# One core, two networks: the start of the first shift's product, of the first norm and of GpSimd's first low part rearranged

## The chip, the cores and the metric

The kernel runs on one core of a Trainium2 chip. The metric is the device time in microseconds (us) of one execution; lower is better. The kernel before took 3178.88 us (median of 3 runs, 3177.70 to 3180.43).

## The reference

Two networks run on 512 tokens of width 1024. What matters here is the start of the first one: a vector `c` is turned into shifts, scales and gates by large matrices, and the first sublayer is an RMS norm with scale and shift, followed by a SwiGLU.

```python
def rmsnorm(x, g):
    inv = lax.rsqrt(jnp.mean(xf * xf, axis=-1, keepdims=True) + EPS)
    return (xf * inv) * g
def sublayer_input(x, g, mod_j):
    shift, scale, gate = mod_j[:, 0], mod_j[:, 1], mod_j[:, 2]
    h = rmsnorm(x, g) * (1 + scale[:, None, :]) + shift[:, None, :]
    return h, (1 + gate)[:, None, :]
c_act = jax.nn.silu(c)                       # c is 1 x 1024
for layer in range(DEPTH):
    mod = (c_act @ mod_w[layer] + mod_b[layer]).reshape(B, N_SUB, 3, D_MODEL)
    h, g = sublayer_input(x, norm_g[layer, 0], mod[:, 0])
    x = x + MACARON_W * g * swiglu(h, ffn_w_gu[layer, 0], ffn_w_down[layer, 0])
    ...
```

## The kernel before

Activations lie transposed, features on the partitions and tokens along the free axis; every large product is done as three TensorE products of a high and a low part of both sides. Weights come as panels of 1 MB: a DMA fills `raw`, ScalarE casts `w_high`, and VectorE (for a few panels GpSimd) subtracts to make `w_low`. For the first norm, `f0`, the matrices of shift (part 0) and scale (part 1) come as four panels each, `first_mods[0..3]` and `[4..7]`, every panel holding 2 x 128 rows of `c`. VectorE sums the weighted rows of each part into `first_acc[part]`, and TensorE adds up the partitions with a column of ones (`first_turn`) into eight columns of PSUM. VectorE adds the bias (`biased`), forms `gain_in`, and then `apply` makes the scaled rows, whose high and low parts TensorE's first product (`first_products`, L806) waits for. The norm's factors, one for each token, are made in two halves of 256 tokens: mean, square root on ScalarE, one Newton step, four diagonal matrices, and a product with ones that spreads them over the partitions.

Of the kernel before, what the change touches and what calls it, by code (L numbers as in the profile page):

```python
# [9 lines left out]
ALU = mybir.AluOpType  # L10
ACT = mybir.ActivationFunctionType
AX = mybir.AxisListType

P = 128
# [41 lines left out]
def build(nc, t, out):  # L56
    S, D = t["x"].shape[1:]
    KD = D // P
    NT = S // P
# [7 lines left out]
    EPS = 1e-6  # L67
    HT = NT // 2
# [6 lines left out]
    with ExitStack() as ctx:  # L75
# [21 lines left out]
        ident = sb("ident", [P, P])  # L97
        ones = sb("ones", [P, P])
# [5 lines left out]
        inv = sb("inv", [P, S])  # L104
# [12 lines left out]
        psum = ctx.enter_context(nc.psum_tensor("psum", [P, 8, 512], F32))  # L117
# [3 lines left out]
        s_high, s_taken, s_square, s_act = (sem(n) for n in ("w_high_cast", "psum_taken", "normed_act", "activated"))  # L121
        s_low, s_gemv, s_norm, s_vec = (sem(n) for n in ("w_low_left", "mod_summed", "normed_dve", "vector_done"))
# [11 lines left out]
        def at(*step):  # L134

            return steps.get(step, (None, 0)) if counting[0] else steps[step]
# [30 lines left out]
        def v(name, i=0, n=1):  # L167
            return vec[:, col[name] + i:col[name] + i + n]
# [121 lines left out]
        first_mods = [a[:, i, :, :].rearrange("p k s -> p (k s)")[:, j * 2 * D:(j + 1) * 2 * D] for a in (h_plain, y_plain) for i in range(2) for j in range(2)]  # L290
        for i in range(len(panels)):
            entries.append(("w", i))
            n = KD + len(entries) - 1 - i
# [59 lines left out]
        def norm_bank(name, h):  # L353
            return pair_of(name, 3) + h
# [23 lines left out]
        row_sums, row_squares = small[:, 64:64 + NT], tiles(10 * S, NT, D)  # L378
        first_acc = [mod_acc[:, :], tiles(20 * S, D)]
        stats = [small[:, 80:96], small[:, 60:76]]  # L380
# [241 lines left out]
        def tensor(q):  # L622
            e = q.engine
# [5 lines left out]
            def take_pair():  # L629
                b = only[0]  # L630
                if b is None:
                    b = 2 * (turn_of[0] % 4)
                    turn_of[0] += 1
                for bank in (b, b + 1):
                    wait_free(bank)
                return b

            def wait_free(bank):
                for step in free[bank]:
                    q.wait_ge(*at(*step))  # L640
# [94 lines left out]

            def first_turn(part):
                b = base_of["mod", 0, 0, part] = take_pair()
                q.wait_ge(*at("first_sum", part))
                for j in range(KD):
                    m = e.matmul(psum[:, b, j:j + 1], first_acc[part][:, j * P:(j + 1) * P], ones[:, 0:1], start=True, stop=True)  # L740
                m.then_inc(*q.up(s_sums, "mod_turned", 0, 0, part))
                free_pair(b, ("mod", 0, 0, part))

# [27 lines left out]
            def broadcast(name, h):  # L771
                b = norm_bank(name, h)
                n = 2 if name == "h0" else 1
                q.wait_ge(*at("norm_diag", name, h, n - 1))
                for which in range(n):
                    m = e.matmul(psum[:, b, which * S // 2:(which + 1) * S // 2], ones[:, :], spread_from[which][:, HALF[h]], start=True, stop=True)
                m.then_inc(*q.up(s_sums, "norm_spread", name, h))
                free[b] = [("normed", name, h)]
# [561 lines left out]
            for j in range(KD):  # L1340
                if j % 2 == 0:
                    b = base_of["x_turned", j] = take_pair()
                for n in range(NT):
                    m = e.transpose(psum[:, b + j % 2, n * P:(n + 1) * P], x_rows[:, n, j * P:(j + 1) * P], ident[:, :])
# [5 lines left out]
            base_of["passage", "f0"] = 0  # L1350
            first_turn(0)
            for h in range(2):
                b = norm_bank("f0", h)
                wait_free(b)
                broadcast("f0", h)
            only[0] = 0
            first_turn(1)
            only[0] = None
# [14 lines left out]
        def scalar(q):  # L1373
            e = q.engine
# [46 lines left out]
            def spread(name, h):  # L1421
                for which in range(2 if name == "h0" else 1):
                    mean, root = (stats[which][:, 4 * i + HT * h:4 * i + HT * (h + 1)] for i in range(2))
                    q.wait_ge(*at("norm_mean", name, h, which))
                    e.activation(root, mean, ACT.Sqrt).then_inc(*q.up(s_square, "norm_root", name, h, which))
# [468 lines left out]
            q.wait_ge(*at("vec_turned"))  # L1894
            e.copy(vec[:, KD:n_vec], psum[:, base_of.get("vec", 0), 0:n_vec - KD]).then_inc(*q.up(s_act, "vec"))
            load_sqrt("f0")
            for h in range(2):
                spread("f0", h)
            for i, a in enumerate((neg_tri, neg_ones)):
                e.copy(neg_parts[:, i, :], a).then_inc(*q.up(s_act, "neg_parts"))  # L1900
            split_to(0)
# [11 lines left out]
        def vector(q):  # L1913
            e = q.engine
            stream, late = [0], [None]

            def first_sums(part, kp):
                q.wait_ge(*at("first_mods", part * KD // 2 + kp))
                q.wait_ge(*at("c_act"))
                acc = first_acc[part]  # L1920
                for k in range(2):
                    w, c = first_mods[part * KD // 2 + kp][:, k * D:(k + 1) * D], v("c_act", 2 * kp + k)
                    if kp == 0 and k == 0:
                        m = e.tensor_scalar(acc, w, c, None, ALU.mult)
                    else:
                        q.wait_ge(*q.newest)
                        m = e.scalar_tensor_tensor(acc, w, c, acc, ALU.mult, ALU.add)
                    m.then_inc(*q.up(s_gemv, "first_sum", part))
# [84 lines left out]
            def spread(name, h):  # L2013
                b = norm_bank(name, h)
                q.wait_ge(*(at("row_square", NT - 1) if name == "f0" else at("gathered", name, h)))
                for which in range(2 if name == "h0" else 1):
                    mean, root, y2 = (stats[which][:, 4 * i + HT * h:4 * i + HT * (h + 1)] for i in range(3))
                    sums = row_sums[:, HT * h:HT * (h + 1)] if name == "f0" else psum[:, b, which * HT:(which + 1) * HT]
                    if which:

                        r = stats[0][:, 4 + HT * h:4 + HT * (h + 1)]
                        e.tensor_tensor(y2, r, r, ALU.mult).then_inc(*q.up(s_norm))
                        q.wait_ge(*q.newest)
                        e.tensor_tensor(mean, sums, y2, ALU.mult).then_inc(*q.up(s_norm))
                        q.wait_ge(*q.newest)
                        sums = mean
                    e.tensor_scalar(mean, sums, 1.0 / D, EPS, ALU.mult, ALU.add).then_inc(*q.up(s_norm, "norm_mean", name, h, which))
                    q.wait_ge(*at("norm_root", name, h, which))
                    newton(mean, root, y2)
                    q.wait_ge(*at("past", "consts", "POOL"))  # L2030
                    for n in range(HT):
                        o = (HT * h + n) * P
                        m = e.tensor_scalar(spread_from[which][:, o:o + P], ident[:, :], root[:, n:n + 1], None, ALU.mult)
                    m.then_inc(*q.up(s_norm, "norm_diag", name, h, which))

            def result(h):

# [590 lines left out]


            for part in range(2):  # L2630
                for kp in range(KD // 2):
                    first_sums(part, kp)
                    if (part, kp) == (1, 0):
                        biased(0, 0, 0)
                        for h in range(2):
                            spread("f0", h)
            split_to(0)
            biased(0, 0, 1)
            gains("f0")
# [11 lines left out]
        def gpsimd(q):  # L2651
# [3 lines left out]
            def split_to(i):  # L2655
                for m, kind, x in entries_to(stream, i):
                    if kind == "w" and panels[x][2] == "POOL":
                        n = sum(p[1] for p in panels[x][1])
                        q.wait_ge(*at("w_high", x))
                        e.tensor_tensor(w_low[raw_at[m]][:, :n], raw[raw_at[m]][:, :n], w_high[x % NW][:, :n].bitcast(F32), ALU.subtract).then_inc(  # L2660
                            *q.up(s_plow, "w_low", x))
# [15 lines left out]
            def ffn(stage):  # L2677
                for row, nk in ROWS_OF_FF:
                    for c0 in range(row, row + nk, 2):
                        if c0:  # L2680
                            take((stage, "gate", c0))
                            take((stage, "up", c0))
                        else:
                            first_products(stage)
                            q.mark("past", (stage, "area"), "POOL")
                    project_back(stage, row, AFTER[stage] if row + nk == FF // P else None)
# [175 lines left out]
            q.mark("past", "consts", "POOL")  # L2862
            q.mark("past", ("norm", "f0"), "POOL")
            split_to(0)
            ffn("f0")
            stick_breaking()
            ffn("f1")
# [245 lines left out]
```

## Time and profile before

| | us |
|---|---|
| median of 3 runs | 3178.88 (3177.70 to 3180.43) |
| the profiled execution's own time | 3177.87 |
| its span | 3175.8 |
| TensorE matmuls busy | 3082.1 (97% of the span) |
| VectorE busy | 1710.9 (54%) |
| ScalarE busy | 1190.4 (37%) |
| GpSimd busy | 250.2 (8%) |
| start of the first matmul of the first product (L806) | 46.64 |
| end of VectorE's last sum for part 1 | 38.36 |

All times inside the kernel are counted from the span's start. TensorE is the engine that is busy nearly throughout, so the span is its work and its gaps; the largest gaps lie ahead of 46.64 us.

### The profile page before, as it was taken

To read this page: it belongs to the slowest core of one execution; us is meant where nothing else is said; L and a number is where in the kernel's file an instruction comes from. 1 tells how busy PE (TensorE), PEld (TensorE's weight loads), DVE (VectorE), ACT (ScalarE), POOL (GpSimd) and SP (SyncE) were. 2 spreads that over 40 slices of the span, in tenths; PEclk is the share of its full clock that TensorE was granted. 3 is DMA by queue.
4 is the path that set the end of the run, shared out by engine and by line. 5 is a ranking of instruction groups with operands and counts; after the bars stand their busy time and mean duration, and the time that the engine had idled before them with its cause. 6 is when DMAs were issued, how large, how long until landed. Compare 5 with 4: busy or idle time off the path is not lost.

```text
span 3175.8 us, 38815 instructions
## 1 busy us (share of the span) xinstructions
PE 3082.1 (97%) x16353; PEld 2592.5 (82%) x16353; DVE 1710.9 (54%) x2370; ACT 1190.4 (37%) x1574; POOL 250.2 (8%) x324
## 2 busy tenths in 40 slices
PE   6999999999999999999999999899999999999998
PEld 5888898888888988888788888778777897777788
DVE  6555553345554653426763332668864356976434
ACT  3222246542222322324742222335573233457422
POOL 0000011110000000000110000012120001212000
PEclk8999999999999999999999999899999999999999
DMA  6555521124555353323132322142322324232222
GB/s 234 177 170 197 172 93 54 54 67 147 185 185 186 112 169 131 99 87 110 51 109 93 102 97 83 54 123 78 100 74 76 106 70 123 77 90 80 80 93 73
DMA packets 290150, 354.23 MB, mean 112 GB/s; under 512 B 10506, under 2 KB 264250, under 8 KB 289978
## 3 DMA queue, kind: packets, MB, share of 16 engines
q1 hardware_dynamic: 289978, 351.76, 34.2%
q8 instruction: 130, 2.13, 0.3%
q14 instruction: 42, 0.34, 0.0%
HBM read 336.52 MB, written 2.10 MB: 107 GB/s over the span
## 4 chain that ended last, share of the span: by engine, by line
PE 85%; DVE 9%; ACT 3%; DMA 1%; issue 1%; POOL 1%; SPq 1%; DVEq 0%; ACTq 0%; POOLq 0%
PE psum L689 52%; PE psum L1236 8%; PE psum L848 6%; PE psum L806 3%; PE psum L1327 3%; PE psum L710 2%; DVE w_low L1951 1%; PE psum L946 1%; PE psum L730 1%; PE psum L1175 1%; DVE psum L2100 1%; PE psum L1154 1%; PE psum L655 1%; DVE h_low L2110 1%; PE psum L802 1%
## 5 line engine op out<-in xcount | busy, mean ns | idle before, releaser
L689 PE MATMUL psum<-h_high,w_high 128*128 128x512 f32 (+1 forms) x1936 | 758.0, 392 | 6.7 <-DVE w_low L1951 5.8
L689 PE MATMUL psum<-h_high,w_low 128*128 128x512 f32 (+1 forms) x1936 | 754.4, 390 | 0.0
L689 PE MATMUL psum<-h_low,w_high 128*128 128x512 f32 (+1 forms) x1936 | 754.3, 390 | 0.0
L1951 DVE TENSOR_TENSOR w_low<-raw,w_high 128x2048 fp32r<-128x2048 f32 (+3 forms) x246 | 547.2, 2235 | 309.4 <-ACT w_high L1385 309.4
L1385 ACT CAST w_high<-raw 128x2048 fp32r<-128x2048 f32 (+4 forms) x254 | 464.7, 1843 | 580.3 <-DMA raw<-in_ffn_w_gu 235.7
L689 PEld LDWEIGHTS psum<-h_high,w_high 128*128 128x128 f32 (+1 forms) x1936 | 362.9, 187 | 87.5 <-issue 9.5
L689 PEld LDWEIGHTS psum<-h_high,w_low 128*128 128x128 f32 (+1 forms) x1936 | 362.8, 187 | 76.9
L689 PEld LDWEIGHTS psum<-h_low,w_high 128*128 128x128 f32 (+1 forms) x1936 | 362.9, 187 | 75.8 <-issue 1.0
L2223 DVE TENSOR_TENSOR area<-area,psum 128x512 f32<-128x512 f32 x88 | 60.2, 684 | 337.5 <-PE psum L689 329.2
L689 PE MATMUL psum<-y_high,w_high 128*128 128x512 f32 x592 | 232.9, 393 | 7.2 <-DVE y_low L2137 3.4
L689 PE MATMUL psum<-y_high,w_low 128*128 128x512 f32 x592 | 231.4, 391 | 0.0
L689 PE MATMUL psum<-y_low,w_high 128*128 128x512 f32 x592 | 231.2, 390 | 0.0
L1454 ACT CAST y_high<-area 128x512 fp32r<-128x512 f32 x102 | 62.7, 620 | 431.7 <-DVE area L2223 400.5
L2142 DVE SCALAR_TENSOR_TENSOR xT<-psum,gain_out,xT 128x512 f32<-128x512 f32 (+1 forms) x156 | 90.7, 623 | 199.8 <-PE psum L689 160.5
L1236 PE MATMUL psum<-h_high,w_high 128*128 128x512 f32 x464 | 186.1, 401 | 0.7 <-ACT area L1766 0.7
L1236 PE MATMUL psum<-h_high,w_low 128*128 128x512 f32 x464 | 181.5, 391 | 0.0
L1236 PE MATMUL psum<-h_low,w_high 128*128 128x512 f32 x464 | 181.2, 391 | 0.0
L2660 POOL TENSOR_TENSOR w_low<-raw,w_high 128x2048 fp32r<-128x2048 f32 x8 | 38.3, 4783 | 1800.2 <-ACT w_high L1385 1800.2
L1968 DVE SCALAR_TENSOR_TENSOR mod_acc<-raw,vec,mod_acc 128x1024 f32<-128x1024 f32 x112 | 143.9, 1285 | 62.3 <-DMA raw<-in_mod_w 57.1
L806 PE MATMUL psum<-h_high,w_high 128*128 128x256 f32 x448 | 132.4, 296 | 10.4 <-DVE h_low L2110 4.6
L848 PE MATMUL psum<-y_high,w_high 128*128 128x256 f32 x480 | 138.9, 289 | 1.3 <-DVE w_low L1951 1.2
L689 PEld LDWEIGHTS psum<-y_high,w_high 128*128 128x128 f32 x592 | 111.6, 189 | 31.9 <-ACT y_high L1454 3.7
(326 smaller groups left out, 5171.7 us busy)
## 6 DMA issues: line engine op xcount, KB each, us to landing
raw<-in_ffn_w_gu SPq DMA_DIRECT2D x88, 1024.0 KB, 5.9
raw<-in_mod_w SPq DMA_DIRECT2D x64, 1024.0 KB, 5.0
raw<-in_w_in SPq DMA_DIRECT2D x64, 1024.0 KB, 5.3
raw<-in_ffn_w_down SPq DMA_DIRECT2D x32, 1024.0 KB, 7.5
raw<-in_ffn_w_down SPq DMA_DIRECT2D x16, 768.0 KB, 4.9
raw<-in_sb_w_qkv SPq DMA_DIRECT2D x12, 1024.0 KB, 5.2
raw<-in_lru_w_in SPq DMA_DIRECT2D x10, 1024.0 KB, 5.2
raw<-in_w_out SPq DMA_DIRECT2D x8, 1024.0 KB, 5.2
```

The lines of the kernel that those rows point to most:

```text
L689: mm = e.matmul(psum[0:width, base + m, :], wv[a][:, at_k, c0:c0 + width], X[b][:, k, :], start=(at_k == 0 and (a, b) == (0, 0)), stop=(at ...
L710: mm = e.matmul(psum[:, base + m, :], wv[a][:, at_k, m * P:(m + 1) * P], X[b][:, k, :], start=(at_k == 0 and (a, b) == COMBOS[0]), stop=(a ...
L806: mm = e.matmul(psum[:, base + m, HALF[h]], wv[a][:, k, m * P:(m + 1) * P], H[b][:, k, HALF[h]], start=first, stop=last)
L848: mm = e.matmul(psum[:, bank, m * S // 2:(m + 1) * S // 2], wv[a][:, at_k, m * P:(m + 1) * P], X[b][:, k, HALF[h]], start=(at_k == 0 and ( ...
L1236: mm = e.matmul(psum[:, bank, :], wv[a][:, k, m * P:(m + 1) * P], H[b][:, k, :], start=first, stop=last)
L1327: mm = e.matmul(psum[:, base + m, :], wv[x][:, k, m * P:(m + 1) * P], Y[y][:, k, :], start=(k == k0 and (x, y) == (0, 0)), stop=(k == k1 - ...
L1385: e.copy(w_high[x % NW][:, :n], raw[raw_at[m]][:, :n]).then_inc(*q.up(s_high, "w_high", x))
L1454: e.copy(Y[0][:, k, :], src).then_inc(*q.up(s_act, "y_high", stage, j))
L1951: e.tensor_tensor(w_low[raw_at[m]][:, :n], raw[raw_at[m]][:, :n], w_high[x % NW][:, :n].bitcast(F32), ALU.subtract).then_inc(*q.up(s_low, ...
L1968: g = e.scalar_tensor_tensor(mod_acc[:, :], w, c, mod_acc[:, :], ALU.mult, ALU.add)
L2142: return e.scalar_tensor_tensor(dst, src, gain_out[:, j:j + 1], dst, ALU.mult, ALU.add)
L2223: e.tensor_tensor(ffn_gated[n % 4], ffn_silu[n % 4], taken_product(up)[:, m, :], ALU.mult).then_inc(*q.up(s_vec, "gated", stage, n))
```

## The change

Three things are changed. TensorE multiplies the panel `first_mods[4]` (the first of part 1; the change's short name calls it that of the shift, in the code it is the scale) with `c_act` itself and keeps the sum in the PSUM columns that `first_turn(1)` then adds `first_acc[1]` to; VectorE sums only the other three panels, and the norm's products with ones are placed between the two. The norm's factors of all four token tiles are made in one pass (`first_spread`), with one square root on ScalarE. GpSimd waits for `gain_in` of `f0` before its first `w_low`.

```diff
--- before.py
+++ after.py
@@ -735,9 +735,20 @@
 
             def first_turn(part):
                 b = base_of["mod", 0, 0, part] = take_pair()
+                if part:
+
+                    q.wait_ge(*at("first_mods", KD // 2))
+                    q.wait_ge(*at("c_act"))
+                    for k in range(2):
+                        for j in range(KD):
+                            e.matmul(psum[:, b, j:j + 1], first_mods[KD // 2][:, k * D + j * P:k * D + (j + 1) * P], v("c_act", k), start=(k, j) == (0, 0), stop=False,
+                                     skip_group_check=True)
+                    for h in range(2):
+                        broadcast("f0", h)
                 q.wait_ge(*at("first_sum", part))
                 for j in range(KD):
-                    m = e.matmul(psum[:, b, j:j + 1], first_acc[part][:, j * P:(j + 1) * P], ones[:, 0:1], start=True, stop=True)
+                    m = e.matmul(psum[:, b, j:j + 1], first_acc[part][:, j * P:(j + 1) * P], ones[:, 0:1], start=part == 0, stop=True,
+                                 skip_group_check=True)
                 m.then_inc(*q.up(s_sums, "mod_turned", 0, 0, part))
                 free_pair(b, ("mod", 0, 0, part))
 
@@ -1350,9 +1361,7 @@
             base_of["passage", "f0"] = 0
             first_turn(0)
             for h in range(2):
-                b = norm_bank("f0", h)
-                wait_free(b)
-                broadcast("f0", h)
+                wait_free(norm_bank("f0", h))
             only[0] = 0
             first_turn(1)
             only[0] = None
@@ -1894,8 +1903,9 @@
             q.wait_ge(*at("vec_turned"))
             e.copy(vec[:, KD:n_vec], psum[:, base_of.get("vec", 0), 0:n_vec - KD]).then_inc(*q.up(s_act, "vec"))
             load_sqrt("f0")
-            for h in range(2):
-                spread("f0", h)
+            mean, root = (stats[0][:, 4 * i:4 * i + NT] for i in range(2))
+            q.wait_ge(*at("norm_mean", "f0", 0, 0))
+            e.activation(root, mean, ACT.Sqrt).then_inc(*q.up(s_square, "norm_root", "f0", 0, 0))
             for i, a in enumerate((neg_tri, neg_ones)):
                 e.copy(neg_parts[:, i, :], a).then_inc(*q.up(s_act, "neg_parts"))
             split_to(0)
@@ -1920,7 +1930,7 @@
                 acc = first_acc[part]
                 for k in range(2):
                     w, c = first_mods[part * KD // 2 + kp][:, k * D:(k + 1) * D], v("c_act", 2 * kp + k)
-                    if kp == 0 and k == 0:
+                    if kp == part and k == 0:
                         m = e.tensor_scalar(acc, w, c, None, ALU.mult)
                     else:
                         q.wait_ge(*q.newest)
@@ -2032,6 +2042,19 @@
                         o = (HT * h + n) * P
                         m = e.tensor_scalar(spread_from[which][:, o:o + P], ident[:, :], root[:, n:n + 1], None, ALU.mult)
                     m.then_inc(*q.up(s_norm, "norm_diag", name, h, which))
+
+            def first_spread():
+
+                mean, root, y2 = (stats[0][:, 4 * i:4 * i + NT] for i in range(3))
+                q.wait_ge(*at("row_square", NT - 1))
+                e.tensor_scalar(mean, row_sums, 1.0 / D, EPS, ALU.mult, ALU.add).then_inc(*q.up(s_norm, "norm_mean", "f0", 0, 0))
+                q.wait_ge(*at("norm_root", "f0", 0, 0))
+                newton(mean, root, y2)
+                q.wait_ge(*at("past", "consts", "POOL"))
+                for h in range(2):
+                    for n in range(HT * h, HT * (h + 1)):
+                        m = e.tensor_scalar(inv[:, n * P:(n + 1) * P], ident[:, :], root[:, n:n + 1], None, ALU.mult)
+                    m.then_inc(*q.up(s_norm, "norm_diag", "f0", h, 0))
 
             def result(h):
 
@@ -2628,12 +2651,11 @@
 
 
             for part in range(2):
-                for kp in range(KD // 2):
+                for kp in range(part, KD // 2):
                     first_sums(part, kp)
-                    if (part, kp) == (1, 0):
+                    if (part, kp) == (0, KD // 2 - 1):
                         biased(0, 0, 0)
-                        for h in range(2):
-                            spread("f0", h)
+                        first_spread()
             split_to(0)
             biased(0, 0, 1)
             gains("f0")
@@ -2862,6 +2884,7 @@
             q.mark("past", "consts", "POOL")
             q.mark("past", ("norm", "f0"), "POOL")
             split_to(0)
+            q.wait_ge(*at("gain", "f0"))
             ffn("f0")
             stick_breaking()
             ffn("f1")
```

## Rows read from the trace of the kernel before

**Rows 1.** Timeline of VectorE, 23 to 39 us: start, duration, engine, line, operation, count.

```profile
23.35 0.75 DVE L1924 TENSOR_SCALAR area<-y_plain,vec 128x1024 f32<-128x1024 f32 x1 [1.48 <-DMA y_plain<-in_mod_w]
...
28.12 0.48 DVE L2033 TENSOR_SCALAR inv<-ident,small 128x128 f32<-128x128 f32 x2
...
30.34 8.02 DVE L1927 SCALAR_TENSOR_TENSOR area<-y_plain,vec,area 128x1024 f32<-128x1024 f32 x6
```

**Rows 2.** The same timeline, TensorE, GpSimd and VectorE, 38 to 45 us.

```profile
38.51 3.55 PE L740 MATMUL psum<-ones,area 128*128 128x1 f32 x16 [7.00 <-DVE area L1927]
39.05 5.88 POOL L2660 TENSOR_TENSOR w_low<-raw,w_high 128x2048 fp32r<-128x2048 f32 x1 [37.27 <-ACT w_high L1385]
42.09 0.17 DVE L1939 TENSOR_TENSOR mod<-psum,vec 128x8 f32<-128x8 f32 x1 [1.53 <-PE psum L740]
42.37 2.58 DVE L1990 SCALAR_TENSOR_TENSOR gain_in<-mod,vec 128x8 f32<-128x8 f32 x1
```

**Rows 3.** One window, 60 to 80 us: busy time by engine, clock, DMA share, GB/s.

```profile
60.00:80.00 20.00, 20.00 (x134) 18.46 (x134) 8.64 (x8) 6.69 (x7) 0.00 (x0) 1.00 0.45 158
```

## The prediction

> The change acts only ahead of the first product, which starts at 46.64 us. There one chain sets the end: the norm's factors, VectorE's sums of the scale, TensorE's turn of them, the bias, the gain, the first scaled rows. Behind it TensorE has no gap [rows 3], so what the chain loses the kernel should lose.
>
> Three terms. First, the factors. Two diagonals take 0.48 us and end at 28.60; the sums begin at 30.34 only because the second half repeats the pass [rows 1]. With all four diagonals in a row they begin near 29.2: 1.1 us. Second, the sums. Six take 8.02 us, 1.34 each; now the first is the plain multiply of 0.75 [rows 1], so 7.4: 0.6 us. The panel taken from VectorE was summed while it waited for the tables anyway, so that work itself was hidden. Third, the gain. It took 2.58 us for eight columns and ended with GpSimd's subtraction (39.05 plus 5.88), while the bias sum, which reads PSUM, took 0.17 beside it [rows 2]: GpSimd held it up. With GpSimd behind it, it takes about 0.17: 2.4 us. Together 4.1 us, first product near 42.5.
>
> What is added is hidden: TensorE's 32 extra instructions at 0.22 us [rows 2] run from about 25.3 to 32.4, the two spreads of 1.2 us each end near 34.8, and the sums are ready near 36.6. GpSimd's low part now ends near 45.6, while the second panel is wanted near 49. The scaled rows have a PSUM operand like the bias sum, so GpSimd should not hold them. TensorE's slow clock at the start of the products could give or take half a microsecond.
>
> The strongest way to the other side: GpSimd, now beside the scaled and low rows, holds them as it held the gain, so that the first product starts no earlier and the second panel waits for its low part, at about 3180 us.
>
> I predict 3174.8 us, range 3172.3 to 3177.6; faster by over 0.2% (below 3172.5) 0.08, within 0.2% 0.88, slower 0.04.

## The result, and the profile after

The changed kernel took 3172.28 us (median of 15 runs, 3170.87 to 3175.81), the kernel before 3179.21 us (15 runs, 3176.59 to 3185.87) beside it: ratio 0.9978, 95% interval 0.9971 to 0.9985, so 6.9 us less (4.8 to 9.2). Timed once more later in the same way, the same two kernels gave 3175.20 us (11 runs) and 3179.74 us (21 runs): ratio 0.9985 (0.9976 to 0.9994), 4.5 us less (1.9 to 7.6). The forecast was 4.1 us less, at 3174.8 us.

| | before | after |
|---|---|---|
| profiled execution's own time | 3177.87 | 3171.80 |
| its span | 3175.8 | 3170.0 |
| start of the first product | 46.64 | 41.34 |
| from there to the end of the span | 3129.2 | 3128.7 |

The two traces differ by 5.3 us when the first product starts, and by 0.5 us more behind it. This is the timeline of the changed kernel from 24 to 42 us, several engines, cut to what answers to [rows 1] and [rows 2] and to TensorE's new work:

```profile
24.33 0.41 ACT L1904 COPY vec<-psum 128x296 f32<-128x296 f32 x1
24.84 0.17 DVE L1949 TENSOR_TENSOR mod<-psum,vec 128x8 f32<-128x8 f32 x1 [3.20 <-ACT vec L1904]
27.25 0.88 DVE L2056 TENSOR_SCALAR inv<-ident,small 128x128 f32<-128x128 f32 x4
28.04 0.75 DVE L1934 TENSOR_SCALAR area<-y_plain,vec 128x1024 f32<-128x1024 f32 x1
28.82 6.71 DVE L1937 SCALAR_TENSOR_TENSOR area<-y_plain,vec,area 128x1024 f32<-128x1024 f32 x5
...
23.56 6.51 PE L744 MATMUL psum<-vec,y_plain 128*128 128x1 f32 x32
29.94 2.05 PE L787 MATMUL psum<-inv,ones 128*128 128x256 f32 x4
35.59 3.58 PE L750 MATMUL psum<-ones,area 128*128 128x1 f32 x16 [3.60 <-DVE area L1937]
...
39.48 0.17 DVE L2000 SCALAR_TENSOR_TENSOR gain_in<-mod,vec 128x8 f32<-128x8 f32 x1
39.73 4.55 POOL L2682 TENSOR_TENSOR w_low<-raw,w_high 128x2048 fp32r<-128x2048 f32 x1 [37.95 <-DVE gain_in L2000]
...
41.34 0.55 PE L817 MATMUL psum<-h_high,w_high 128*128 128x256 f32 x1 [2.18 <-DVE h_low L2133]
```

The gain takes 0.17 us, and GpSimd starts right behind it. TensorE's 32 instructions end at 30.07, the norm's products with ones (the spreads) at about 32.0, and TensorE then waits 3.60 us for VectorE's sums: all that was added is hidden. In the whole trace's list of waits, TensorE's wait ahead of the first product (its wait for the last low part of the first rows) fell as follows, first the kernel before, then the changed one:

```profile
PE psum L806 <- DVE h_low L2110: 4.6, 1, 4.6
```

```profile
PE psum L817 <- DVE h_low L2133: 2.2, 1, 2.2
```

Not all of the 5.3 us need come from the change. ScalarE's copy of the turned tables starts at 24.33. Of what was changed only two things lie ahead of it: VectorE no longer sums the first panel of part 1 there, and TensorE's 32 instructions begin at 23.56. In the kernel before the copy started at 25.24 (timeline of ScalarE):

```profile
25.24 0.39 ACT L1895 COPY vec<-psum 128x296 f32<-128x296 f32 x1
```

From this copy to the first product it was 21.40 us before (46.64 less 25.24) and is 17.01 now: 4.39 us less. The other 0.91 us was gained ahead of the copy, where TensorE turns the tokens for ScalarE. Windows of the kernel before, then of the changed one (columns as in [rows 3]; TensorE's matmuls are the first count):

```profile
15.00:17.00 2.00, 2.00 (x12) 2.00 (x11) 0.54 (x1) 1.01 (x1) 0.00 (x0) 1.00 1.02 408
17.00:18.00 1.00, 1.00 (x6) 1.00 (x5) 0.96 (x2) 0.38 (x1) 0.00 (x0) 1.00 1.05 418
19.00:20.00 1.00, 1.00 (x10) 0.85 (x8) 0.81 (x2) 0.74 (x1) 0.00 (x0) 1.00 1.05 351
```

```profile
15.00:17.00 2.00, 2.00 (x11) 2.00 (x10) 0.68 (x1) 1.01 (x1) 0.00 (x0) 1.00 1.02 408
17.00:18.00 1.00, 1.00 (x10) 1.00 (x9) 0.96 (x2) 0.55 (x1) 0.00 (x0) 1.00 1.00 394
```

The same transposes run at about 6 in a microsecond and then at 10; the step comes at 17 us in one trace and later than 18 in the other. Whether it comes with the change was the second open question of the experiments.

### The profile page after: what moved, and what is told of

Same layout as the page of the kernel before. It is cut to its first block, busy times and chain, and to the rows that moved or that the text cites. A ratio compares the mean times of both kernels' runs of the same rounds, so it can differ in the third digit from the quotient of the medians.

```text
span 3170.0 us, 38870 instructions
## 1 busy us (share of the span) xinstructions
PE 3085.6 (97%) x16385; PEld 2595.0 (82%) x16385; DVE 1705.2 (54%) x2363; ACT 1189.8 (38%) x1573; POOL 249.5 (8%) x324
## 4 chain that ended last, share of the span: by engine, by line
PE 84%; DVE 9%; ACT 3%; DMA 1%; issue 1%; SPq 1%; POOL 0%; DVEq 0%; ACTq 0%; POOLq 0%
PE psum L689 51%; PE psum L1247 8%; PE psum L859 6%; PE psum L817 3%; PE psum L1338 3%; PE psum L710 2%; DVE w_low L1961 1%; PE psum L957 1%; PE psum L730 1%; PE psum L1186 1%; DVE psum L2123 1%; PE psum L1165 1%; PE psum L655 1%; DVE h_low L2133 1%; PE psum L813 1%
## 5 line engine op out<-in xcount | busy, mean ns | idle before, releaser
L689 PE MATMUL psum<-h_high,w_high 128*128 128x512 f32 (+1 forms) x1936 | 757.1, 391 | 4.3 <-DVE w_low L1961 3.7
L689 PE MATMUL psum<-h_high,w_low 128*128 128x512 f32 (+1 forms) x1936 | 753.5, 389 | 0.0
L689 PE MATMUL psum<-h_low,w_high 128*128 128x512 f32 (+1 forms) x1936 | 753.4, 389 | 0.0
L689 PEld LDWEIGHTS psum<-h_high,w_high 128*128 128x128 f32 (+1 forms) x1936 | 362.7, 187 | 85.6 <-issue 7.3
L689 PEld LDWEIGHTS psum<-h_high,w_low 128*128 128x128 f32 (+1 forms) x1936 | 362.6, 187 | 77.0
L689 PEld LDWEIGHTS psum<-h_low,w_high 128*128 128x128 f32 (+1 forms) x1936 | 362.7, 187 | 76.0 <-issue 1.0
L689 PE MATMUL psum<-y_high,w_high 128*128 128x512 f32 x592 | 232.6, 393 | 7.3 <-DVE y_low L2160 3.4
L689 PE MATMUL psum<-y_high,w_low 128*128 128x512 f32 x592 | 231.2, 390 | 0.0
L689 PE MATMUL psum<-y_low,w_high 128*128 128x512 f32 x592 | 230.9, 390 | 0.0
L689 PEld LDWEIGHTS psum<-y_high,w_high 128*128 128x128 f32 x592 | 111.6, 188 | 32.1 <-ACT y_high L1463 3.8
```

The source lines that it names most:

```text
L689: mm = e.matmul(psum[0:width, base + m, :], wv[a][:, at_k, c0:c0 + width], X[b][:, k, :], start=(at_k == 0 and (a, b) == (0, 0)), stop=(at ...
```

## The experiments

Two questions: what each part of the change is worth, above all whether GpSimd really held the gain; and whether what the first measurement shows beyond 4.4 us is the change's. Executions differ ahead of the copy and in TensorE's clock later, so the parts are read from the copy's start to the first product's.

### The changed kernel without GpSimd's wait

```diff
-            q.wait_ge(*at("gain", "f0"))     # gpsimd, ahead of ffn("f0")
```

> The changed kernel without GpSimd's wait for the gain: its first low part may start once its w_high is there, near 38.8 us. Theory A, a vector instruction with only SBUF operands that meets the running GpSimd subtraction is held until that ends: the subtraction runs 38.8 to 43.4, the gain that could start at 39.5 ends near 43.4 (about 3.9 us long), the first product starts 3.7 us later than with the wait, and of 5.3 us gained there only some 1.5 are left; the kernel takes 3.7 us more than the changed one, near 3176. Theory B, the gain costs a fixed 2.6 us beside GpSimd: first product 2.4 us later, kernel near 3174.7. Theory C, its length before had nothing to do with GpSimd: 0.17 us, no difference in the first product. All three say that scaled and low rows keep 0.49 and 0.48 us. The order of the first product's start is read from the trace, as each execution's later stretches of low clock move its end by some 2 us.

Measured: 3178.53 us (before beside it 3179.74; ratio 0.9994, 0.9985 to 1.0002). The timeline of VectorE, GpSimd and TensorE:

```profile
40.59 3.32 DVE L2000 SCALAR_TENSOR_TENSOR gain_in<-mod,vec 128x8 f32<-128x8 f32 x1
39.39 4.49 POOL L2682 TENSOR_TENSOR w_low<-raw,w_high 128x2048 fp32r<-128x2048 f32 x1 [37.61 <-ACT w_high L1394]
45.60 0.55 PE L817 MATMUL psum<-h_high,w_high 128*128 128x256 f32 x1 [5.33 <-DVE h_low L2133]
```

The gain ends at 43.91, GpSimd's subtraction at 43.88. It is neither 0.17 us (theory C) nor 2.6 (theory B): its length is whatever is left of GpSimd's instruction. Between copy (25.45) and first product (45.60) lie 20.15 us, 3.14 more than with the wait. Theory A had forecast some 3.7: the gain started 1.1 us later than it expected (40.59 for 39.5), with the late copy, and GpSimd ended only 0.5 later (43.88 for 43.4). The forecast time, near 3176, missed by 2.5 us: it was counted from 3172.28, the changed kernel's first median. Counted from its second median, 3175.20 (below), 3.14 more is 3178.3. The SBUF page of the Trainium skill ("Who interferes with whom") states this rule: a VectorE instruction with two inputs in SBUF and a GpSimd instruction that reads SBUF exclude each other, and the later one waits for all of the other. The trace agrees, with 3.32 us for eight columns; the rows with one input in PSUM kept their 0.49 us beside GpSimd in the changed kernel.

### The kernel before with GpSimd's wait alone

```diff
+            q.wait_ge(*at("gain", "f0"))     # gpsimd, ahead of ffn("f0")
```

> The kernel before with GpSimd's wait alone. Theories A and B: the gain takes 0.17 us, the first product starts 2.4 us earlier than in the kernel before (44.2 if the run begins like the profile of before, 43.3 if it begins like that of the changed kernel), the time is 2.4 us less, near 3176.8. Theory C: the gain stays at 2.6 us and nothing moves. On the other open point, the copy of the tables' columns on ScalarE, which began at 25.24 us before and at 24.33 in the changed kernel: if that is a draw of the single execution, the runs of this study lie at either value whatever part of the change they hold; if it comes with the change, this run and the one with TensorE's multiply undone lie at 25.2.

Measured: 3177.06 us, 2.7 less than the kernel before (ratio 0.9988, 0.9979 to 0.9996). The timeline:

```profile
24.17 0.41 ACT L1895 COPY vec<-psum 128x296 f32<-128x296 f32 x1
41.31 0.17 DVE L1990 SCALAR_TENSOR_TENSOR gain_in<-mod,vec 128x8 f32<-128x8 f32 x1
43.17 0.55 PE L806 MATMUL psum<-h_high,w_high 128*128 128x256 f32 x1 [2.18 <-DVE h_low L2110]
```

19.00 us between copy and first product, 2.40 less than the 21.40 of before, as forecast. And the copy starts at 24.17, the earliest of all traces, with no other part of the change in the kernel.

### The norm's factors in two halves again

```diff
-                        first_spread()
+                        for h in range(2):
+                            spread("f0", h)
```

ScalarE's square root is split in the same way.

> The changed kernel with the norm's factors made in two halves again. If the pass over all tokens is worth what the two traces show (from the end of the bias to the first sum of part 1: 4.43 us before, 3.03 after), the first product starts 1.4 us later than in the changed kernel, counted from the bias of part 0, and the kernel takes 1.4 us more, near 3173.7. If the repeated half was hidden, nothing moves.

Measured: 3178.51 us (ratio 0.9994, 0.9985 to 1.0003). The timeline:

```profile
24.91 0.39 ACT L1904 COPY vec<-psum 128x296 f32<-128x296 f32 x1
27.79 0.48 DVE L2042 TENSOR_SCALAR inv<-ident,small 128x128 f32<-128x128 f32 x2
29.41 0.48 DVE L2042 TENSOR_SCALAR inv<-ident,small 128x128 f32<-128x128 f32 x2
29.81 0.75 DVE L1933 TENSOR_SCALAR area<-y_plain,vec 128x1024 f32<-128x1024 f32 x1
43.12 0.55 PE L817 MATMUL psum<-h_high,w_high 128*128 128x256 f32 x1 [2.18 <-DVE h_low L2132]
```

18.21 us between copy and first product, 1.20 more than in the changed kernel, so the repeated half was not hidden. The forecast 1.4 was near. The forecast time (3173.7) missed by 4.8 us: it was counted from 3172.28, and even from the second median, 3175.20, 1.20 more is 3176.4, 2.1 us under what was measured.

### VectorE sums all four panels again

```diff
-            for kp in range(part, KD // 2):
+            for kp in range(KD // 2):
-                    if (part, kp) == (0, KD // 2 - 1):
+                    if (part, kp) == (1, 0):
```

TensorE's products with `first_mods[4]` are taken out, and the spreads stand ahead of `first_turn(1)`.

> The changed kernel with VectorE summing all four panels of part 1 again, the first of them ahead of the norm's factors, and TensorE multiplying none. Main theory: that panel is summed while VectorE waits for the tables' columns, so only the swap of a plain multiply (0.75 us) for a multiply-add (1.34) returns: first product 0.55 us later, kernel near 3172.9. Rival: the panel's 2.0 us of sums and TensorE's 32 instructions count (VectorE's sums end 2 us later, or TensorE's clock at the first product changes because it did nothing before): first product or its first 50 matmuls 2 us later, kernel near 3174.3.

Measured: 3175.69 us, 4.1 less than the kernel before (ratio 0.9986, 0.9977 to 0.9995). The timeline:

```profile
23.90 1.28 DVE L1928 SCALAR_TENSOR_TENSOR area<-y_plain,vec,area 128x1024 f32<-128x1024 f32 x1
24.76 0.39 ACT L1895 COPY vec<-psum 128x296 f32<-128x296 f32 x1
28.65 8.02 DVE L1928 SCALAR_TENSOR_TENSOR area<-y_plain,vec,area 128x1024 f32<-128x1024 f32 x6
42.54 0.55 PE L806 MATMUL psum<-h_high,w_high 128*128 128x256 f32 x1 [2.18 <-DVE h_low L2124]
```

17.78 us between copy and first product, 0.77 more than in the changed kernel; the rival's 2 us are not there. VectorE's extra two operations (23.11 to 25.18) end within 0.03 us of the copy, so the panel itself was hidden, as the main theory says. The time was again forecast from 3172.28, as 3172.9; from 3175.20, 0.77 more is 3176.0.

### Both kernels once more

> The changed kernel once more, as it is. From the tables' copy on ScalarE to the first product the traces show 21.40 us before and 17.01 after, 4.4 us less. Theory D: that is all that the change does; the rest of the 6.9 us between the two medians is the executions' own spread (when the run's first stretch ends, and how many stretches of the lower clock it has later). Then this repeat shows a median some 3 to 6 us under the kernel before, near 3175, the same 17.0 us between copy and first product, and a copy anywhere between 24.2 and 25.5. Theory E: the change has a further effect later in the kernel of 2 to 3 us: the median is again 6.5 us or more under that of before, and the low clock behind 100 us (65.8 us in the first trace, 66.7 before) is again no more than before's.

> The kernel before once more, timed against itself and traced, to show the spread of executions. Both theories: ratio to itself 1.000 within 0.001, 21.4 us from the tables' copy to the first product, gain of 2.6 us. Theory D: the copy's start and the low clock behind 100 us (66.7 us in the first trace) differ from the first trace by as much as the two kernels' traces differ from one another.

Measured together: the changed kernel 3175.20 us (3172.62 to 3177.51, 11 runs), the kernel before against itself 3180.74 us (11 runs) beside 3179.74 (21 runs), ratio 1.0001 (0.9992 to 1.0010). The changed kernel's two medians, 3172.28 and 3175.20, lie further apart than the runs within each explain: 9 of the first 15 runs are under 3172.62, the lowest of the second 11. What made the first measurement lower as a whole isn't shown. The changed kernel's second trace, then the second of the kernel before:

```profile
25.23 0.40 ACT L1904 COPY vec<-psum 128x296 f32<-128x296 f32 x1
40.36 0.17 DVE L2000 SCALAR_TENSOR_TENSOR gain_in<-mod,vec 128x8 f32<-128x8 f32 x1
42.23 0.55 PE L817 MATMUL psum<-h_high,w_high 128*128 128x256 f32 x1 [2.18 <-DVE h_low L2133]
```

```profile
25.46 0.39 ACT L1895 COPY vec<-psum 128x296 f32<-128x296 f32 x1
42.60 2.58 DVE L1990 SCALAR_TENSOR_TENSOR gain_in<-mod,vec 128x8 f32<-128x8 f32 x1
39.06 6.10 POOL L2660 TENSOR_TENSOR w_low<-raw,w_high 128x2048 fp32r<-128x2048 f32 x1 [37.27 <-ACT w_high L1385]
46.88 0.55 PE L806 MATMUL psum<-h_high,w_high 128*128 128x256 f32 x1 [4.59 <-DVE h_low L2110]
```

17.00 us for the changed kernel and 21.42 for the one before, within 0.02 of their first traces, while the copies moved by 0.90 and 0.22.

GpSimd's subtraction takes 5.88 and 6.10 us in the two traces of the kernel before, and 4.55 in the changed kernel. These are VectorE's subtraction of a panel ahead of the gain, both its inputs in SBUF too, in the kernel before and in its repeat, and then in the changed kernel without the wait:

```profile
38.28 2.29 DVE L1951 TENSOR_TENSOR w_low<-raw,w_high 128x2048 fp32r<-128x2048 f32 x1
```

```profile
38.51 2.28 DVE L1951 TENSOR_TENSOR w_low<-raw,w_high 128x2048 fp32r<-128x2048 f32 x1
```

```profile
36.56 2.28 DVE L1961 TENSOR_TENSOR w_low<-raw,w_high 128x2048 fp32r<-128x2048 f32 x1
```

In the first two GpSimd's subtraction starts (39.05 and 39.06) while VectorE's still runs, and ends 4.36 and 4.37 us behind its end (40.57 and 40.79). In the third VectorE's has ended (38.84) before GpSimd's starts (39.39), which then takes 4.49. So in the kernel before the hold went both ways: VectorE's subtraction held GpSimd's, and GpSimd's, ending later by it, held the gain.

The chain of waits says when the second kind of product (L689) begins, behind the 192 matmuls of the first (start, duration, what). The kernel before, its repeat, the changed kernel, its repeat:

```profile
71.27 43.55 PE psum L689 x192
```

```profile
71.55 43.55 PE psum L689 x192
```

```profile
66.02 43.55 PE psum L689 x192
```

```profile
67.27 2.75 PE psum L689 x12
```

| trace | copy starts | first product | between | L689 begins | span | from L689 to the end |
|---|---|---|---|---|---|---|
| before | 25.24 | 46.64 | 21.40 | 71.27 | 3175.8 | 3104.5 |
| before, again | 25.46 | 46.88 | 21.42 | 71.55 | 3176.2 | 3104.7 |
| changed | 24.33 | 41.34 | 17.01 | 66.02 | 3170.0 | 3104.0 |
| changed, again | 25.23 | 42.23 | 17.00 | 67.27 | 3171.9 | 3104.6 |
| changed, no wait | 25.45 | 45.60 | 20.15 | 70.75 | 3174.8 | 3104.0 |
| before, with the wait | 24.17 | 43.17 | 19.00 | 68.34 | 3170.2 | 3101.9 |
| changed, two halves | 24.91 | 43.12 | 18.21 | 68.91 | 3178.5 | 3109.6 |
| changed, VectorE's sums | 24.76 | 42.54 | 17.78 | 68.44 | 3174.4 | 3106.0 |

The copy's start doesn't follow the change: it is 24.17 in a kernel that has only the wait and 25.23 in the changed one itself. The rest behind L689 is the same program in all eight and varies by 7.7 us with the trace; between the two kernels in question it differs by 0.5 and 0.1 us. Theory D holds as far as the traces go, and theory E's signs are absent: the median is 4.5 us under that of before and not 6.5, and the low clock behind 100 us summed to 76.2 us in the changed kernel's repeat (65.8 in its first trace) against 70.2 in that of before (66.7). One part of D's forecast missed: the copy of the kernel before moved by only 0.22 us between its traces, less than the 0.91 between the two kernels. The low clock alone doesn't give the time: 10.4 us more of it in the changed kernel's repeat went with 0.6 us more behind L689.

## Why the mechanism was right and the forecast range just missed

The cause of the measured gain is the shorter chain ahead of the first product: from ScalarE's copy of the tables to the first product it took 21.40 and 21.42 us in two traces of the kernel before and 17.01 and 17.00 in two of the changed one, 4.4 us less. The time fell by 6.9 us (4.8 to 9.2) in the first measurement and by 4.5 (1.9 to 7.6) in the second.

- **What bounds, and that a gain there is kept.** The forecast said that the chain ahead of the first product sets the end, and that TensorE has no gap behind it, which it read from the 20 us from 60 to 80. That a gain is kept is right: from the second kind of product on, the two kernels' traces needed 3104.5 and 3104.7 us before, 3104.0 and 3104.6 after. That there is no gap is true of those 20 us alone. Later TensorE does wait, for ScalarE for example 13.1 us in two places before and 13.5 after, but these waits stay about as long and don't take up the gain.
- **The instruction held by GpSimd, forecast 2.4 us.** Right in cause and size. GpSimd's subtraction held VectorE's eight-column instruction that forms the gain: it took 2.58 us and takes 0.17 now that GpSimd waits for it. With GpSimd's wait as the only change the first product came 2.40 us earlier against the copy, and the kernel took 3177.06 us against 3179.74. What the forecast didn't see is that the sum's terms lean on each other: with the other two parts in place and the wait left out, the instruction lasted 3.32 us, until GpSimd's ended. There the other two parts were worth 1.25 us in the one trace (21.40 less 20.15), with the wait 1.99 (19.00 less 17.01). Without the wait the first product follows the end of GpSimd's subtraction, so the two parts are worth only what they bring that end forward: counted from the copy it fell from 19.69 to 18.43 us, as a VectorE subtraction that had run into GpSimd's before (GpSimd's took 5.88 us) was over when it started (4.49). Since the forecast counted the wait on the kernel before and the parts on top of it, its sum came out near all the same.
- **The norm's factors, made in one pass, forecast 1.1 us.** With the two halves put back, 1.20 us were lost.
- **VectorE's sums of the scale, one panel fewer, forecast 0.6 us.** With VectorE summing all four panels again, 0.77 us were lost: 8.02 us for six multiply-adds against 7.49 for one multiply and five, 0.53, and the rest mostly in the multiply-add starting later behind the last diagonal (0.99 us from the start of the four diagonals to it, against 0.79). TensorE's taking over of a whole panel, 2.0 us of VectorE's work, brought no more, since VectorE had been idle there.
- **What was to be hidden.** TensorE's 32 instructions and the products that spread the factors ended 3.6 us ahead of VectorE's sums, and 2.3 us in the second trace. GpSimd's low part, forecast to end near 45.6 us, ended at 44.28 and 45.16, and TensorE shows no wait for it. The scaled rows (VectorE, one input in PSUM) kept 0.49 us beside GpSimd, so the other way out that the forecast named, that GpSimd holds them like the eight-column instruction and the kernel takes about 3180 us, did not come. TensorE's slow clock at the start of the products, put at half a microsecond either way, shows in the first 192 products: 24.63 and 24.67 us before, 24.68 and 25.04 after.
- **The step that failed** is the sum of 4.1 us together with what was allowed for everything outside the chain. The forecast time was 3174.8 us with a range from 3172.3 to 3177.6, and 3172.28 lies 0.02 under it. The sum was 0.3 us short: the factors measured 1.20 for 1.1 and the sums 0.77 for 0.6, 4.4 in all. Everything else was put at nothing within 2.5 us. In the first pair of traces the span fell by 5.8 us: 4.4 in the chain, 0.9 ahead of it, where the copy of the tables started earlier, and 0.5 behind the first product. Whole measurements vary by more than the 2.5: the changed kernel's own medians were 3172.28 of 15 and 3175.20 of 11 runs. Three places where executions differ are seen in the eight traces taken of the two kernels and of those between them. The copy of the tables started anywhere from 24.17 to 25.46 us, whatever part of the change was in. The first 192 products took from 24.63 to 25.90 us. Behind them the same program took 3101.9 to 3109.6 us; the longest had a mean granted clock of 0.984, the shortest of 0.987. That the second median falls near the forecast time is in part luck of the same kind.

What stays open: the interval of the first measurement starts at 4.8 us less, and 4.4 lies just outside; that of the second holds it. The changed kernel's first runs were lower as a whole (9 of 15 under the lowest of the second 11), and why stays open. No trace shows a place where the change gives more than 4.4 us, but two pairs of traces can't exclude an effect of one or two microseconds on the stretches of low clock later in the kernel.

## What to carry to other kernels

Look for a tiny VectorE instruction that takes microseconds and ends with a GpSimd instruction, as the 128x8 one did here (2.58 and 3.32 us for 0.17): if the chain runs through it, let GpSimd start behind it. Here both sides had all their inputs in SBUF; VectorE's instructions with one input in PSUM were not held. Look also for what holds the holder: here a VectorE subtraction made GpSimd's 5.88 and 6.10 us long instead of 4.55. Terms of a sum that meet the same held instruction don't add up one by one; undo and do each alone. A change of 0.14% in a kernel of 3 ms (4.4 us) is not far above the spread of medians of some ten runs (2.9 us between two of the changed kernel, 1.5 among those of the kernel before), but the distance between two events in the trace reproduced to 0.02 us, so measure from an event ahead of the change to one behind it, and give a range for the time that holds the spread of the medians as well.

## What the runs showed of the hardware that was not expected

These are windows of the traces; TensorE's matmuls are the first count, and the granted clock is the third figure from the end. In the turn of the tokens (transposes of 128x128) TensorE ran 11 or 12 in 2 us and, from some point on, 10 in 1 us, while the granted clock in the records is 1.00 in both stretches. The repeat of the changed kernel shows the step between the first and the last of these windows:

```profile
15.00:17.00 2.00, 2.00 (x11) 2.00 (x10) 0.49 (x1) 1.01 (x1) 0.00 (x0) 1.00 1.03 410
17.00:18.00 1.00, 1.00 (x7) 1.00 (x6) 0.96 (x2) 0.31 (x1) 0.00 (x0) 1.00 1.01 406
19.00:20.00 1.00, 1.00 (x10) 0.85 (x8) 0.76 (x2) 0.75 (x1) 0.00 (x0) 1.00 1.04 336
```

So the rate of equal instructions shows a step there that the clock's record doesn't; what makes it isn't shown. The granted clock at the start of the products was again 0.50 (the level of 1.2 GHz) in the changed kernel, though TensorE had run 32 more instructions up to 30 us, and how long it stayed there differed between two traces of one program. The changed kernel first, then its repeat, whose first product starts 0.9 us later:

```profile
42.00:44.00 2.00, 2.00 (x11) 2.00 (x11) 1.89 (x6) 1.12 (x3) 2.00 (x1) 0.50 0.16 64
44.00:46.00 2.00, 2.00 (x17) 2.00 (x16) 1.93 (x5) 1.00 (x3) 0.28 (x1) 0.86 0.01 4
```

```profile
44.00:46.00 2.00, 2.00 (x12) 2.00 (x11) 1.93 (x5) 0.97 (x3) 1.17 (x1) 0.50 0.01 4
46.00:48.00 2.00, 2.00 (x17) 2.00 (x17) 1.81 (x5) 0.95 (x2) 0.00 (x0) 0.94 0.00 0
```
